# The causal mask of a stick-breaking attention: products with a table on TensorE, or predicated zeros on VectorE

### What does this kernel compute?

```python
def stick_breaking_attention(q, k, v):
    s_len, d = q.shape[2], q.shape[3]
    scale = 1.0 / math.sqrt(d)
    outs = []
    for blk in range(s_len // SB_BLOCK):
        q0 = blk * SB_BLOCK
        k_end = q0 + SB_BLOCK
        qb = q[:, :, q0:k_end]
        kb = k[:, :, :k_end]
        vb = v[:, :, :k_end]
        z = jnp.einsum('bhqd,bhkd->bhqk', qb, kb) * scale
        t_idx = q0 + jnp.arange(SB_BLOCK)[:, None]
        s_idx = jnp.arange(k_end)[None, :]
        mask = s_idx < t_idx
        log_keep = jnp.where(mask, jax.nn.log_sigmoid(-z), 0.0)
        suffix = lax.cumsum(log_keep, axis=3, reverse=True) - log_keep
        weights = jnp.where(mask, jnp.exp(jax.nn.log_sigmoid(z) + suffix), 0.0)
        outs.append(jnp.einsum('bhqk,bhkd->bhqd', weights, vb))
    return jnp.concatenate(outs, axis=2)
```

### What was edited?

The three mask products of each head are gone, and with them the table `hide_r`; the scores go out unmasked. Instead VectorE writes zeros where the table `neg_tri` is set (`copy_predicated` with a tile of zeros): over the diagonal blocks of the softplus before it is split and summed, and over the diagonal blocks of the weights before the products with the values. Each of these two steps is two instructions of 128x256 elements. ScalarE's exponential of the weights now signals `w_raw`, and VectorE signals `w_done` behind the zeros; the scores of the next head but one wait for `w_raw`, the products with the values for `w_done`. VectorE waits for its own softplus before it writes the zeros. Two semaphores of earlier stages are used again, and two later waits are counted up for that.

```diff
--- before.py
+++ after.py
@@ -504,8 +504,9 @@
     CONSTS = [("ident", ident), ("neg_tri", neg_tri), ("before", before), ("cos64", cos64), ("sin64", sin64)]
     cols_landed = sem("cols_landed")
     tri_r, minus_r, ident_r = (at(n, 140 + i / 2, [P, P], FR) for i, n in enumerate(("neg_tri_r", "neg_ones_r", "ident_r")))
-    hide_r = at("hide_r", 141.5, [P, 2, P], FR)
+    zeros = at("zeros", 141.5, [P, 2, P])
     rounded = sem("tables_rounded")
+    zeros_set = sem("zeros_set")
     N_CONSTS = 16 * len(CONSTS)
     fills = sem("fills")
     def norm_qkv_sync(sp):
@@ -585,9 +586,7 @@
         dve.tensor_copy(tri_r[:, :], neg_tri[:, :]).then_inc(rounded, 1)
         dve.tensor_copy(minus_r[:, :], neg_ones[:, :]).then_inc(rounded, 1)
         dve.tensor_copy(ident_r[:, :], ident[:, :]).then_inc(rounded, 1)
-        for b in range(2):
-            ins = dve.tensor_scalar(hide_r[:, b, :], neg_tri[:, :], BIG, None, ALU.mult)
-        ins.then_inc(rounded, 1)
+        dve.memset(zeros[:, :, :], 0.0).then_inc(zeros_set, 1)
 
     def norm_qkv_scalar(act):
         act.wait_ge(cols_landed, 16)
@@ -671,6 +670,14 @@
     def tiles_of(h):
         return range(UPTO_V[h] - TILES_V[h], UPTO_V[h])
 
+    l_raw, w_raw, RAW_BEFORE = first_low_done, first_high_done, 1
+
+    def hidden(dve, t):
+        for o, n in ((0, 4 * P), (7 * P, P)):
+            two = t[:, o:o + 2 * n].rearrange("p (b n) -> p b n", b=2)[:, :, 0:P]
+            ins = dve.copy_predicated(two, wide(neg_tri[:, :].bitcast(U32), [P, 2, P], 1), zeros[:, :, :])
+        return ins
+
     SECOND_V = [tiles_of(h)[1] for h in range(HEADS) if TILES_V[h] == 2]
 
     def span(j):
@@ -709,7 +716,7 @@
         def scores(h):
             g = h // 2
             if h >= 2:
-                pe.wait_ge(w_done, h - 1)
+                pe.wait_ge(w_raw, RAW_BEFORE + h - 1)
             if h % 2 == 0:
                 pe.wait_ge(moved[g % 2], OTHER_ROWS * (g // 2 + 1))
             for j in (1, 0, 2, 3):
@@ -721,13 +728,8 @@
                     r = HD * (1 - h % 2)
                     keys = sb_other[g % 2][r:r + HD, 0, (j - 1) * P:j * P]
                     queries = sb_other[g % 2][r:r + HD, 1, (j - 1) * P:3 * P]
-                pe.matmul(Z[h % 2][:, o:o + n], keys, queries, start=(j != 3), stop=False, skip_group_check=True)
-            pe.matmul(Z[h % 2][:, 0:P], ident_r[:, :], hide_r[:, 0, :], start=False, stop=True, skip_group_check=True)
-            firsts = Z[h % 2][:, S:S + 2 * 3 * P].rearrange("p (b n) -> p b n", b=2)[:, :, 0:P]
-            pe.matmul(firsts, ident_r[:, :], hide_r[:, :, :], start=False, stop=True, skip_group_check=True)
-            o = SEG[2 * P]
-            pe.matmul(Z[h % 2][:, o:o + P], ident_r[:, :], hide_r[:, 0, :], start=False, stop=True,
-                      skip_group_check=True).then_inc(z_done, 1)
+                mm = pe.matmul(Z[h % 2][:, o:o + n], keys, queries, start=(j != 3), stop=True, skip_group_check=True)
+            mm.then_inc(z_done, 1)
 
         def logs(h):
             def last(j, n):
@@ -764,7 +766,7 @@
 
         ret_v_tile(0)
         pe.wait_ge(bank_free, V_T + 4)
-        pe.wait_ge(rounded, 4)
+        pe.wait_ge(rounded, 3)
         scores(0)
         ret_v_tile(1)
         scores(1)
@@ -797,7 +799,13 @@
         def softplus(h):
             dve.wait_ge(z_ln, h + 1)
             dve.scalar_tensor_tensor(out=za[h % 2][:, :], in0=Z[h % 2], scalar=0.0, in1=za[h % 2][:, :],
-                                     op0=ALU.max, op1=ALU.add).then_inc(l_done, 1)
+                                     op0=ALU.max, op1=ALU.add).then_inc(l_raw, 1)
+            dve.wait_ge(l_raw, RAW_BEFORE + h + 1)
+            hidden(dve, za[h % 2]).then_inc(l_done, 1)
+
+        def weights_hidden(h):
+            dve.wait_ge(w_raw, RAW_BEFORE + h + 1)
+            hidden(dve, zw[h % 2]).then_inc(w_done, 1)
 
         def sums(h):
             z = za[h % 2]
@@ -822,6 +830,7 @@
             dve.tensor_tensor(y_lo[:, p, :], psum[:, 6, :], y_hi[:, p, :].bitcast(F32), ALU.subtract)\
                .then_inc(y_low, 1)
         dve.wait_ge(bank_free, V_T + 4)
+        dve.wait_ge(zeros_set, 1)
         ret_v_out(0)
         size(0)
         ret_v_out(1)
@@ -840,6 +849,7 @@
             ret_v_out(tiles[0])
             if h + 1 < HEADS:
                 logs_low(h + 1)
+            weights_hidden(h)
             for j in tiles[1:]:
                 ret_v_out(j)
             if h + 2 < HEADS:
@@ -863,7 +873,7 @@
             act.wait_ge(c_done, h + 1)
             if h >= 2:
                 act.wait_ge(y_done, h // 2)
-            act.activation(zw[h % 2][:, :], Z[h % 2], ACT.Exp).then_inc(w_done, 1)
+            act.activation(zw[h % 2][:, :], Z[h % 2], ACT.Exp).then_inc(w_raw, 1)
 
         def high(p):
             act.wait_ge(y_done, p + 1)
@@ -1041,7 +1051,7 @@
             sp.dma_start(dec[b][:, :], d["decay"][h]).then_inc(r_landed[b], 16)
 
     even_block, EVEN_COUNTED = first_landed, 16
-    first_block, BLOCKS_COUNTED = first_high_done, 1
+    first_block, BLOCKS_COUNTED = first_high_done, 1 + HEADS
 
     def pair_scores(h, o, n):
         at_col = o if h % 2 == 0 else 1280 if o == SEG[256] else 1536 + o
@@ -1092,7 +1102,7 @@
 
     def mean_square(pe, h):
         if h == 0:
-            pe.wait_ge(rounded, 5)
+            pe.wait_ge(rounded, 4)
         pe.wait_ge(sq_split, SUMS_LOW + h + 1)
         pe.matmul(psum[:, 5 + h % 3, :], ones_r[:, :], sq_hi[h][:, :], start=True, stop=False)
         pe.matmul(psum[:, 5 + h % 3, :], ones_r[:, :], sq_lo[h % 2][:, :], start=False, stop=True).then_inc(rm_done, 1)
```

### Where does the old version spend its time?

One profiled execution on the slowest core, in us unless ns is written; L12 is line 12 of the kernel. 1 busy time (PEld: TensorE's weight loads), 2 busy tenths in 40 slices (PEclk: granted clock), 3 DMA queues, 4 the chain that ended last, 5 costly groups with the idle time before them and its releaser, 6 DMA issues.

```text
span 1574.5 us, 20093 instructions
## 1 busy us (share of the span) xinstructions
PE 1550.3 (98%) x7516; PEld 1263.7 (80%) x7516; DVE 980.6 (62%) x1234; ACT 790.5 (50%) x926; POOL 591.0 (38%) x254
## 2 busy tenths in 40 slices
PE   9999999999999899999999999999999999999998
PEld 7888788687878788888889868767888888888886
DVE  6366211783465699999987479773454574656556
ACT  5265222435245588888875251695334353434344
POOL 1422354533442232232221746444332335252524
PEclk9999999999999999999999999999999999999999
DMA  5421242212237799999976314401420405050411
GB/s 206 128 74 54 80 148 95 106 54 107 82 111 294 276 420 413 386 389 385 390 276 254 116 67 142 131 1 54 160 81 27 161 27 187 28 187 27 171 57 54
DMA packets 50055, 252.18 MB, mean 160 GB/s; under 512 B 9984, under 2 KB 12800, under 8 KB 23744
## 3 DMA queue, kind: packets, MB, share of 16 engines
q1 hardware_dynamic: 43344, 237.89, 41.0%
q0 software_dynamic: 5184, 8.40, 1.5%
q10 hardware_dynamic: 1456, 4.92, 0.8%
HBM read 235.57 MB, written 16.78 MB: 160 GB/s over the span
## 4 chain that ended last, share of the span: by engine, by line
PE 84%; issue 5%; DVE 5%; DMA 2%; ACT 2%; POOL 2%; SPq 0%; ACTq 0%; DVEq 0%; POOLq 0%; PEldq 0%
PE psum L232 23%; PE psum L234 23%; PE psum L233 23%; POOL w_both L148 2%; PE psum L703 2%; PE psum L2402 2%; PE psum L2437 1%; PE psum L1080 1%; PE psum L2425 1%; PE psum L1373 1%; DMA moe_w<-in_w_moe 1%; PE psum L705 1%; PE psum L724 1%; PE psum L2726 1%; PE psum L1059 1%
## 5 line engine op out<-in xcount | busy, mean ns | idle before, releaser
L148 POOL TENSOR_TENSOR w_both<-raw,w_both 128x2048 fp32r<-128x2048 f32 x62 | 288.9, 4659 | 438.0 <-ACT w_both L142 403.1
L1391 DVE TENSOR_TENSOR moe_lo<-moe_w,moe_hi 128x2048 fp32r<-128x2048 f32 x100 | 228.0, 2291 | 35.7 <-ACT moe_hi L1381 34.8
L232 PE MATMUL psum<-x_hi,w_both 128*128 128x512 f32 (+1 forms) x624 | 241.8, 388 | 2.6 <-POOL w_both L148 2.6
L234 PE MATMUL psum<-x_hi,w_both 128*128 128x512 f32 (+1 forms) x624 | 239.5, 384 | 0.0
L233 PE MATMUL psum<-x_lo,w_both 128*128 128x512 f32 (+1 forms) x624 | 239.5, 384 | 0.0
L142 ACT ACTIVATE w_both<-raw 128x2048 fp32r<-128x2048 f32 x67 | 128.0, 1911 | 196.3 <-PE psum L234 194.3
L1381 ACT ACTIVATE moe_hi<-moe_w 128x2048 fp32r<-128x2048 f32 x100 | 191.3, 1915 | 34.3 <-PE psum L234 16.6
L2854 POOL TENSOR_TENSOR unit_lo<-mlp_raw,unit_hi 128x2048 fp32r<-128x2048 f32 x24 | 111.1, 4630 | 180.2 <-ACT unit_hi L2849 102.6
L232 PEld LDWEIGHTS psum<-x_hi,w_both 128*128 128x128 f32 x624 | 117.3, 188 | 27.7 <-issue 3.1
L233 PEld LDWEIGHTS psum<-x_lo,w_both 128*128 128x128 f32 x624 | 117.3, 188 | 23.2 <-issue 0.5
L234 PEld LDWEIGHTS psum<-x_hi,w_both 128*128 128x128 f32 x624 | 117.2, 188 | 23.3
(11 more groups left out here) (438 smaller groups left out, 3358.2 us busy)
## 6 DMA issues: line engine op xcount, KB each, us to landing
raw<-in_w_dense SPq DMA_DIRECT2D x67, 1024.0 KB, 4.9
moe_w<-in_w_moe_ahead SPq DMA_DIRECT2D x54, 1024.0 KB, 13.2
moe_w<-in_w_moe SPq DMA_DIRECT2D x48, 1024.0 KB, 13.8
mlp_raw<-in_w_mlp SPq DMA_DIRECT2D x28, 1024.0 KB, 4.9
yrow<-expert_rows SPq DMA_DIRECT2D x8, 512.0 KB, 7.1
res<-in_x SPq DMA_DIRECT2D x4, 512.0 KB, 6.7
decay<-in_decay SPq DMA_DIRECT2D x8, 256.0 KB, 5.2
hn_rows<-hn_tok ACTq DMA_DIRECT2D x4, 512.0 KB, 6.3
```

The lines of the kernel that those rows point to most:

```text
L148: pool.tensor_tensor(w_lo[c % RING][:, :], raw[c % RING][:, :], w_hi[c % RING][:, :].bitcast(F32), ALU.subtract).then_inc(lo_ready, 1)
L232: pe.matmul(out, lh, rh, start=first, stop=False, **more)
L234: return pe.matmul(out, ll, rh, start=False, stop=last, **more)
L1391: dve.tensor_tensor(ring_lo[s][:, :], ring[s][:, :], ring_hi[s % MOE_HI][:, :].bitcast(F32), ALU.subtract).then_inc(moe_low, 1)
```

### How fast was the old version?

| | us |
|---|---|
| median of 3 runs | 1571.61 (1571.59 to 1572.9) |
| span of the profiled execution | 1574.5 |
| PE busy | 1550.3 (98%) |
| PEld busy | 1263.7 (80%) |
| DVE busy | 980.6 (62%) |
| ACT busy | 790.5 (50%) |
| POOL busy | 591.0 (38%) |

### What was expected?

TensorE was taken to set the time, with VectorE's turn already closed. The last three turns' 4.65 us plus 1.45 us at the end gave +6.1 us, forecasting 1577.7 us, range 1574.3 to 1583.0 us.

### What happened to the run time?

Run time went up by 0.83%.

| | before | after |
|---|---|---|
| median, us | 1572.26 (1571.59 to 1577.3, 4 runs) | 1586.09 (1585.57 to 1590.36, 4 runs) |
| span of the profiled execution, us | 1574.5 | 1588.3 |
| start of the last products with the values, us of the span | 166.99 | 185.53 |

The kernel became slower: the ratio is 1.0083, 95% interval 1.0067 to 1.0098, about 13 us (the medians differ by 13.8). I had forecast slower, but only 1577.7 us, and the range ended at 1583.0 us.

What follows compares the result with a forecast made beforehand.

Steps and rivals of the forecast that it cites:

- VectorE's turn: Absolute value, ScalarE's exponential and logarithm, softplus, sums, low logs, value tile: 9.58 us, claimed already closed, without idle time.
- My sum: Delay of the attention's end: 4.65 us reaching the last logs plus 1.45 us before the last values, +6.1 us.
- A copy of 128x256: Each predicated copy on VectorE, four per head: estimated at 0.42 us, 0.35 us from start to start.
- Three turns at 1.55 us: Last three VectorE turns, with fewer value tiles: each head's copies add 1.55 us, so 4.65 us reaches the last logs.
- the 2.6 us of slack: Early heads with two value tiles: some 2.6 us of slack absorbs the copies, and TensorE gains 0.39 us each.
- The 1.45 us at the end: Weights' mask behind the last tile's reduction on VectorE: the last values wait 0.69 + 0.75 = 1.45 us more.
- The step that failed: Two copies over the weights per head on VectorE, entered at 0.7 us per head.
- The mask products, 3.1 us of TensorE at most: Three products dropped per head, 0.39 us of TensorE: eight heads give back at most 3.1 us; saving becomes waiting in last turns.

Runs made afterwards that it cites:

- the second trace of after: The kernel after, unchanged, run and traced once more on the same chip: 1586.41 us, ratio 1.0090 to before.

### Why was the prediction wrong?

**The direction and a part of the mechanism were right.** I said that VectorE's turn from one absolute value to the next is closed at the end of the attention, so that what is added to it reaches TensorE. With GpSimd's subtractions of 2048 columns cut to 16 (the low parts of four weight chunks are left out), only the copies' own length is left. The kernel then took 1578.9 us, a ratio of 1.0025 (1.0008 to 1.0042) to before, about 4 us (6.2 by the medians); in its trace the last products with the values start 7.5 us later than before. My sum was 6.1 us. That it lies so near is in part luck, as its terms show.

**The terms inside it.** A copy of 128x256 was put at 0.42 us and took 0.44; a pair took 0.78. Three turns at 1.55 us were to bring 4.65 us to the last low logs (the low part of the last softplus). In the run with the shortened subtractions the last full turn took 10.91 us (145.33 to 156.24) against 9.58, so 1.33 more, and the last low logs came 3.3 us late (164.52 against 161.25). Only that last turn was closed. In the two turns before it VectorE still waited for TensorE in before, 0.53 us ahead of the absolute value at 133.03 and 0.82 us ahead of the reduction at 140.80, and they grew by only 0.87 and 0.61 us; 0.57 us of the delay was there when they began (123.53 against 122.96). Nor did an early turn with two value tiles always have the 2.6 us of slack that I gave it: the one from 100.30 to 110.38 had 0.55 us and grew by 0.85. The 1.45 us at the end, for the reduction and the weights' mask ahead of the last values, was right: TensorE waited 1.47 us there. Between the last low logs and the end a term was missing: TensorE's clock. In that run TensorE sat idle 2.17 us for the last high logs, and from 160 to 170 us its granted clock was 0.76, where it had been 1.00 before:

```profile
164.03 0.85 PE L742 MATMUL psum<-sb_log_hi,neg_tri_r 128*128 128x512 f32 x4 [2.17 <-ACT sb_log_hi L868]
...
168.46 0.63 PE L710 MATMUL psum<-w_both,x_hi 128*128 128x512 f32 x1
168.89 0.41 PE L712 MATMUL psum<-w_both,x_lo 128*128 128x256 f32 x1
169.10 0.63 PE L710 MATMUL psum<-w_both,x_hi 128*128 128x512 f32 x1
...
172.16 0.39 PE L710 MATMUL psum<-w_both,x_hi 128*128 128x512 f32 x1
172.39 0.28 PE L712 MATMUL psum<-w_both,x_lo 128*128 128x256 f32 x1
172.50 0.39 PE L710 MATMUL psum<-w_both,x_hi 128*128 128x512 f32 x1
```

A step of two products takes 0.64 us (168.46 to 169.10) at 1.2 GHz and 0.34 us (172.16 to 172.50) at 2.4 GHz. The last value tile was reduced 5.95 us later than before (173.05 against 167.10), 2.7 us more than the low logs were late; that is the slow clock. So this trace has 3.3 + 2.7 + 1.45 us where I had 4.65 + 1.45. Of the six executions, the two with a mean granted clock of 1.000 took 1576.4 and 1576.5 us, the others, at 0.997 or 0.998, 1578.6 to 1581.0 us. So it seems that not every execution paid for the clock, but only one of them was traced.

**The step that failed.** The weights' copies were entered at 0.7 us per head wherever they stand, as if only their length counted; that they could be held by GpSimd was put at nothing, without a reason. Main cause of the measured outcome: in three of the eight heads (two in a second traced execution) the pair of copies over the weights met a subtraction of GpSimd that lasts 4.6 us, and took 5.15 to 5.19 us instead of 0.78. That is 4.4 us each, in the one engine whose turn had little or no slack, and ahead of the absolute value that starts the next head. Behind the three holds the absolute value starts 3.6 us (103.78 against 100.15), then 7.0 us (130.49 against 123.53), then 11.3 us (156.64 against 145.33) later than in the run with the shortened subtractions, and the last products with the values start 11.0 us later than there. Five runs show the cause:

- With GpSimd's subtractions shortened all copies took 0.45 us, and the ratio to before fell from 1.0083 to 1.0025; the same shortening in the kernel before changed nothing (1.0001, 0.9989 to 1.0012). So the holds are about 0.58% of the time, 9 of the 13 us (by the medians 7 to 8 of 13.8).
- With the copies over the logs alone (the hidden weights left unmasked), which meet no subtraction, the kernel took 1574.9 us (1.0012); with the copies over the weights alone and the mask products back, 1586.5 us (1.0077) with three long pairs. Equal counts of equal copies, and 11.6 us between them. The mask products, 3.1 us of TensorE at most, are too small for that: the place of the copies makes the difference.
- With the same copies over the weights placed behind the next absolute value, where VectorE waited 2.64 us for ScalarE, the kernel took 1576.6 us (1.0015).

The rest, about 4 us by the ratios and 6 by the medians, is the copies' own length with the clock behind it; the logs' part of that is 2 us. The three mask products of a head, 0.39 us of TensorE, turned into waiting once VectorE led, as I had said; in early heads they gave little back, too: the third head's absolute value starts at 100.15 with the shortened subtractions against 100.30 before.

**What could have been seen in the trace of before.** GpSimd's subtractions begin there at 97.49, 120.33 and 142.97, just as VectorE's last subtraction of two SBUF tiles (`sb_sums_lo`, 97.50, 120.17, 142.81) runs, and last 4.99, 4.80 and 4.87 us instead of 4.6:

```profile
97.50 0.55 DVE L818 TENSOR_TENSOR sb_sums_lo<-sb_sums,sb_sums_hi 128x384 fp32r<-128x384 f32 x1
```

```profile
97.49 4.99 POOL L148 TENSOR_TENSOR w_both<-raw,w_both 128x2048 fp32r<-128x2048 f32 x1 [13.19 <-ACT w_both L142]
120.33 4.80 POOL L148 TENSOR_TENSOR w_both<-raw,w_both 128x2048 fp32r<-128x2048 f32 x1 [17.85 <-ACT w_both L142]
142.97 4.87 POOL L148 TENSOR_TENSOR w_both<-raw,w_both 128x2048 fp32r<-128x2048 f32 x1 [17.84 <-ACT w_both L142]
```

Behind it VectorE had only operations that read PSUM until GpSimd was done, and their durations are the usual ones. The copies were put into just that gap. The Trainium skill, SBUF — State Buffer, section "Who interferes with whom", states that a VectorE instruction with two SBUF inputs contends with a GpSimd instruction that reads SBUF, and that whichever issues first holds the shared ports for its whole length. The traces agree in both orders: 4.55 us of GpSimd, from 98.42, hold the second copy of the pair that began at 98.13, and in the second trace of after the pair that began at 98.51 passes in 0.77 us while GpSimd, from 98.82, takes 4.89 us.

**Not settled.** Whether two or three holds fall into an execution is known for the two traced ones only (1586.36 and 1590.36 us). Why single executions of one kernel differ by some 5 us elsewhere stays open; the trace of before and that of before with the shortened subtractions are 0.1 us apart at 518 us (518.36 against 518.25), 4.3 us at 549 us (548.52 against 544.18), behind a stretch where the experts' weights arrive, and 3.2 us at the end. That ports are what the two engines share is the account of that page of the Trainium skill; the runs show only that the one waits for the other. What the slow clock costs by itself in after was not measured apart.

### What carries over to other kernels?

Before a VectorE instruction with two SBUF inputs goes into a gap, look at what GpSimd does in that gap: with a long SBUF operation there, the price is not the instruction's length but what is left of GpSimd's. Read neighbours that now and then last some tenths longer than their like (4.99 against 4.6 us) as a sign that two engines already meet. And put work of an engine whose turn is closed behind the operation that starts the other engine's next step: over the kernel before, measured beside each, the logs' copies alone cost 2.2 us, with the weights' copies ahead of the absolute value it was 13.0 us, and with them behind it 3.2 us.

### What did the runs show of the hardware?

- A predicated copy of 128x256 float32 under a mask of 32-bit words takes 0.44 us alone and 4.85 us at most when a GpSimd subtraction of 128x2048 stands ahead of it; a reduction out of PSUM begun while the subtraction runs keeps its 0.68 us (99.19 in the second trace of after, within GpSimd's 98.82 to 103.71).
- The order of arrival decides, and a few hundredths of a us tip it: where the pair of copies began 0.29 us ahead of the subtraction (98.13 and 98.42) it was held, where it began 0.31 us ahead (98.51 and 98.82) it got through. The same program had three holds in one execution and two in another, and its last products with the values started at 185.53 and 180.18.
- Idle times of 2 us on TensorE at the end of a stage that is otherwise full came with stretches at half its clock (0.76 granted from 160 to 170 us with the shortened subtractions, 0.79 from 170 to 180 in after), with a step of two products at 0.64 instead of 0.34 us. Not every such wait did: in after TensorE waited 2.18 us ahead of the product at 122.51, and the granted clock was 1.00 from 116 to 126 and from 126 to 131 us.
